# Even mixer of a hybrid trunk: order of normalised rows, Silus, taps and stack evictions

### Which function is being tuned?

```python
def even_mixer(h, hist_a, hist_b, w_in, conv_a_w, conv_a_b, ln_a_g, ln_a_b, conv_b_w, w_out):
    z = h @ w_in
    a_val, a_gate, b_x, b_b, b_c = jnp.split(
        z, [D_A, 2 * D_A, 2 * D_A + D_B, 2 * D_A + 2 * D_B], axis=-1)
    a = a_val * jax.nn.sigmoid(a_gate)
    a_ext = jnp.concatenate([hist_a, a], axis=1)
    a = causal_dwconv(a_ext, conv_a_w) + conv_a_b          # 31 taps
    a = jax.nn.silu(layernorm(a, ln_a_g, ln_a_b))
    bx = b_c * b_x
    b_ext = jnp.concatenate([hist_b, bx], axis=1)
    b = b_b * causal_dwconv(b_ext, conv_b_w)               # 3 taps
    y = jnp.concatenate([a, b], axis=-1) @ w_out
    return y, a_ext[:, -(CONV_A - 1):], b_ext[:, -(CONV_B - 1):]
...
        h = modulate(rmsnorm(x, norm_g[l, 0]), sh1, sc1)
        x = x + g1[:, None, :] * y
        h = modulate(rmsnorm(x, norm_g[l, 1]), sh2, sc2)
        x = x + g2[:, None, :] * (jnp.square(jax.nn.relu(h @ w_ff1[l])) @ w_ff2[l])
```

### What was edited?

On TensorE, the first group of the output projection waits for each chunk of `mo` ahead of the matmul that reads it, where it waited for all eight ahead of the first. On VectorE, `short_conv` is split into the product (`mix`), the taps and the carry; for group 3 the first segment's `ln_apply` comes after two products, ahead of all taps, and the first segment's gate ahead of the last segment's taps. ScalarE runs the first segment's Silus after the first taps of two segments; in block 0 the third segment's first tap follows them. For group 1, the evictions of the next stack come ahead of the taps on both engines.

```diff
-        def gemm(b, wt, oc, s, key, src, nk=KC, hni=None):
+        def gemm(b, wt, oc, s, key, src, nk=KC, hni=None, mixer=None):
...
+                if mixer is not None:
+                    pe.wait_ge(*at("mo" if mixer % 2 == 0 and k < 4 else "mo2", b, mixer, s, k))
                 mm = pe.matmul(t[:, 0:n], wt[:, k, oc * 128:(oc + 1) * 128], src[:, k, o:o + n],
                                start=(k == 0), stop=(k == nk - 1))
...
                     for oc in range(4):
-                        if g == 0 and oc == 0:
-                            for k in range(KC):
-                                pe.wait_ge(*at("mo" if l % 2 == 0 and k < 4 else "mo2", b, l, s, k))
-                        gemm(b, wslot("out", b, l, g), oc, s, ("out", b, l, s, 4 * g + oc), src)
+                        gemm(b, wslot("out", b, l, g), oc, s, ("out", b, l, s, 4 * g + oc), src,
+                             mixer=l if g == 0 and oc == 0 else None)
...
             for s in segs(b):
+                stacked(b, l, 2, s)
                 tap0(b, l, 1, s)
-                stacked(b, l, 2, s)
...
-            for s in segs(b):
-                tap0(b, l, 3, s)
+            tap0(b, l, 3, 0)
+            tap0(b, l, 3, 1)
             silu(b, l, 0)
+            if b == 0:
+                tap0(b, l, 3, 2)
...
+        def carry_bx(b, l, j):
+
+            dve.tensor_copy(out=carry_b[l // 2][:, j, :], in_=bxe[:, PB:PB + 2]).then_inc(*inc("bcarried", b, l, j))
+
-        def short_conv(b, l, j, s):
+        def mix(b, l, j, s):
...
+        def short_conv(b, l, j, s):
+            mix(b, l, j, s)
             if s > 0:
                 taps(b, l, j, s - 1)
             if s == LAST[b]:
                 taps(b, l, j, s)
-                dve.tensor_copy(out=carry_b[e][:, j, :], in_=bxe[:, PB:PB + 2]).then_inc(*inc("bcarried", b, l, j))
+                carry_bx(b, l, j)
...
             for s in segs(b):
-                short_conv(b, l, 1, s)
+                mix(b, l, 1, s)
                 stacked(b, l, 2, s)
+            for s in segs(b):
+                taps(b, l, 1, s)
+            carry_bx(b, l, 1)
...
-            for s in segs(b):
-                short_conv(b, l, 3, s)
+            mix(b, l, 3, 0)
+            mix(b, l, 3, 1)
             ln_apply(b, l, 0)
-            for s in segs(b):
+            taps(b, l, 3, 0)
+            if b == 0:
+                mix(b, l, 3, 2)
+                taps(b, l, 3, 1)
+            gate_b(b, l, 3, 0)
+            taps(b, l, 3, LAST[b])
+            carry_bx(b, l, 3)
+            for s in range(1, len(segs(b))):
                 gate_b(b, l, 3, s)
```

### What does the profiler show before the change?

One profiled execution on the slowest core, in us unless ns is written; L12 is line 12 of the kernel. 1 busy time (PEld: TensorE's weight loads), 2 busy tenths in 40 slices (PEclk: granted clock), 3 DMA queues, 4 the chain that ended last, 5 costly groups with the idle time before them and its releaser, 6 DMA issues.

```text
span 3154.9 us, 52629 instructions; the slowest of 8 cores (3144.2 to 3154.9 us)
## 1 busy us (share of the span) xinstructions
PE 2955.5 (94%) x19120; PEld 1544.8 (49%) x19120; DVE 1369.8 (43%) x2545; ACT 1147.8 (36%) x2057; POOL 228.1 (7%) x435
## 2 busy tenths in 40 slices
PE   3889999899999899999999889999999989999997
PEld 1555664556655466545655334444444334444443
DVE  2565415753145643276423464136422564146422
ACT  3455304442044632155323353134412353134411
POOL 1020101000000100010000010001000010000000
PEclk9999999999999999999999999999999999999999
DMA  9556873378732388543337634344443234444441
GB/s 190 97 95 103 146 125 63 61 117 134 119 60 49 49 134 138 83 82 58 77 55 150 138 61 84 71 83 77 77 81 67 42 61 84 78 76 83 72 81 54
DMA packets 53354, 280.27 MB, mean 89 GB/s; under 512 B 7888, under 2 KB 14464, under 8 KB 23920
## 3 DMA queue, kind: packets, MB, share of 16 engines
q0 software_dynamic: 36944, 250.56, 46.8%
q1 hardware_dynamic: 16160, 26.34, 3.5%
HBM read 506.72 MB, written 13.24 MB: 165 GB/s over the span
## 4 chain that ended last, share of the span: by engine, by line
PE 83%; DVE 6%; issue 4%; ACT 4%; DMA 2%; POOL 0%; DVEq 0%; ACTq 0%; SPq 0%; POOLq 0%
PE ps L415 76%; PE ps L375 2%; PE ps L471 2%; DVE tmpn L953 1%; PE ps L448 1%; DMA ring<-w_ada 1%; DMA C<-bs 1%; ACT h L699 1%; PE ps L400 1%; DVE x L982 1%; DVE tmpn L1236 0%; DVE cb L1022 0%; DVE x L1284 0%; PE ps L594 0%; ACT vnb L832 0%
## 5 line engine op out<-in xcount | busy, mean ns | idle before, releaser
L415 PE MATMUL ps<-h,ring 128*128 128x384 bf16 (+1 forms) x7360 | 1407.9, 351 | 26.1 <-DVE aext L1096 12.8
L415 PEld LDWEIGHTS ps<-h,ring 128*128 128x128 bf16 x7360 | 718.5, 99 | 670.0 <-issue 66.5
L415 PE MATMUL ps<-fbuf,wide 128*128 128x384 bf16 (+1 forms) x5120 | 966.1, 347 | 0.1
L415 PEld LDWEIGHTS ps<-fbuf,wide 128*128 128x128 bf16 x5120 | 499.4, 98 | 441.4 <-issue 1.9
L1257 DVE TENSOR_TENSOR fbuf<-tmpw 128x384 bf16<-128x384 f32 (+1 forms) x640 | 396.4, 623 | 512.0 <-ACT tmpw L871 511.9
L667 ACT ACTIVATE sq<-x 128x384 bf16<-128x384 f32 (+1 forms) x344 | 191.0, 561 | 982.6 <-DVE x L982 950.7
L871 ACT ACTIVATE tmpw<-ps 128x384 f32<-128x384 f32 (+1 forms) x640 | 339.3, 533 | 562.8 <-PE ps L415 559.3
L982 DVE SCALAR_TENSOR_TENSOR x<-ps,modsP,x 128x256 f32<-128x256 f32 (+2 forms) x320 | 203.5, 641 | 683.3 <-PE ps L415 683.3
L699 ACT ACTIVATE h<-tmpn,modsP 128x512 bf16<-128x512 f32 (+2 forms) x320 | 191.2, 634 | 53.1 <-DVE tmpn L953 51.0
L953 DVE SCALAR_TENSOR_TENSOR tmpn<-x,modsP,rs 128x384 f32<-128x384 f32 (+2 forms) x304 | 180.7, 635 | 67.2 <-ACT rs L675 50.2
L415 PE MATMUL ps<-mo,ring 128*128 128x384 bf16 (+1 forms) x640 | 138.2, 364 | 34.4 <-ACT mo L760 33.2
(11 more groups left out here) (128 smaller groups left out, 1541.1 us busy)
## 6 DMA issues: line engine op xcount, KB each, us to landing
ring<-w_ff POOLq DMA_DIRECT2D x64, 1024.0 KB, 10.7
wide<-w_ff POOLq DMA_DIRECT2D x64, 1024.0 KB, 10.1
ring<-w_ada POOLq DMA_DIRECT2D x48, 1024.0 KB, 10.7
ring<-w_even POOLq DMA_DIRECT2D x28, 1024.0 KB, 11.7
ring<-w_odd POOLq DMA_DIRECT2D x24, 1024.0 KB, 10.1
x<-x_b POOLq DMA_DIRECT2D x3, 1536.0 KB, 38.8
y_b<-x SPq DMA_DIRECT2D x3, 1536.0 KB, 9.9
xahead<-x_b POOLq DMA_DIRECT2D x4, 1024.0 KB, 7.9
```

What stands on the lines that cost most here:

```text
L415: mm = pe.matmul(t[:, 0:n], wt[:, k, oc * 128:(oc + 1) * 128], src[:, k, o:o + n], start=(k == 0), stop=(k == nk - 1))
```

### How long did it take before?

| what | before |
|---|---|
| median of 3 runs | 3149.63 us (3149.16 to 3150.84) |
| the profiled execution | 3156.51 us, span 3154.9 us on core 5 |
| TensorE matmul busy | 2955.5 us (94%) |
| VectorE busy | 1369.8 us (43%) |
| ScalarE busy | 1147.8 us (36%) |
| GpSimd busy | 228.1 us (7%) |
| mean granted TensorE clock | 0.983 on core 5 |

### What did the forecast say?

TensorE was taken to bound the kernel, so only its waits could give time back. 10 us (second block), 4 us (first block) and 5 us (stack evictions) sum to 19 us: 3131 us, range 3121 to 3142.

### What happened to the run time?

Change in run time: -0.71%.

The changed kernel takes 3129.63 us (median; four of its five executions lie at 3127.05 to 3131.12 us) against 3149.64 us before, a ratio of 0.9929 (95% interval 0.9917 to 0.9942): about 20 us, or 0.6 to 0.8%, faster.

What follows compares the result with a forecast made beforehand.

Steps and rivals of the forecast that it cites:

- 14 us at the last stage of the mixer: Last group up to the output projection, even layers: earlier normalisation gives 10 us in the second block, 4 us in the first.
- 5 us at the stack evictions: Stack evictions put ahead of the taps: saves 5 us of TensorE's waits, since delayed gates may be waited for a little.
- most of the 7.5 us, say 5 us: TensorE's four waits for VectorE's stack evictions, 7.5 us in all, longest 3.2 us: about 5 us comes back.
- the forecast's first step: Whole kernel: TensorE bounds it, so only its waits can give time back; no arithmetic is added or removed.
- VectorE's chain up to the first residual: Second block: taps, gates and second segment's normalisation still precede the first residuals, so these end only about 2 us earlier.
- The other side: Statistics matmuls take over the wait; delayed taps cost 3 us per even layer against 1.5 us saved: 3156 us; slower 0.04.

### Why was the prediction right, and which of its terms were not?

The time was forecast as 3131 us, 19 us faster, from 14 us at the last stage of the mixer and 5 us at the stack evictions. It came out at 3129.63 us, 20 us faster (ratio 0.9929, 0.9917 to 0.9942). The direction and the sum held; the terms were almost the other way round. That two errors cancelled to within 2 us is luck.

**The main cause is the stack evictions.** With them alone moved ahead of the taps the kernel took 3133.6 to 3136.5 us in its lowest executions, against 3149.4 to 3150.9 us of the kernel before run beside it (ratio 0.9949, 0.9913 to 0.9985). The stage between the long convolution's second and third group fell from 20.2 to 14.4 us in one layer of the second block, from 18.5 to 14.4 us in the other, and by 3.4 us in each layer of the first. The step "most of the 7.5 us, say 5 us" read one line of the wait table, that of VectorE's evictions. ScalarE evicts three of each five pieces of the same stacks, and its lines in the same table had 5.2 and 1.5 us more. With VectorE's evictions alone moved, the stage gained 4.7 and 3.0 us in the second block and only 0.7 us a layer in the first; the rest needed ScalarE's as well. Nor does a wait always end with its own length: behind a 3.21 us wait the granted clock was 0.66 over 5 us, that is, partly at 1.2 of 2.4 GHz, and 16 matmuls took 5.30 us, which take 3.62 us at the full clock. The Trainium skill (TensorE: Matmul & The Clock Gate, What's actually happening) names these two levels and says that the clock is at the lower one after an idle stretch; this trace agrees in part, since slow matmuls followed 12 of the 16 waits of 3.2 us before and not the other four. So the forecast's first step, that only TensorE's waits can give time back, left out the slow matmuls behind them.

**The last stage: the mechanism was right, the size under half.** The forecast was that the first segment's multiplications start 5.6 us earlier and the projection follows, but that the first statistics matmul, which needs the first residual, holds part of it back; 5 us in each layer of the second block and 2 us in each of the first. Measured in the changed kernel, from the end of the input projection to the second statistics matmul: 2.6 and 4.1 us in the second block, 0.7 us gained and 1.6 us lost in the first; 5.8 us of the 14. The multiplications did start right behind the second product, and TensorE's gap ahead of the projection fell from 8.66 to 1.45 us; then the statistics matmul waited 2.62 us, with slow matmuls behind it. The forecast had VectorE's chain up to the first residual end about 2 us earlier; counted from the second product it ended at 12.2 us, and at 11.7 us before (second block, second layer). What the forecast missed is that the early multiplications run while GpSimd is still subtracting the mean of the second segment: four took 5.25 us, not the 2.49 us of the row that the sum was based on, where GpSimd had finished. With GpSimd's subtraction cut to 32 columns they took 2.49 us again and the stage in the second block fell from 14.7 and 14.5 to 10.6 us. With the first three residuals put ahead of the second segment's multiplications the stage fell to 10.6 us as well, and the kernel by about 8 us more, to 3119.9 to 3122.4 us. So in the second block the early start was lost only through both together, a longer VectorE chain and a residual at its end; taking away either gives it back. In the first block, with two more segments to normalise, the same reordering only moved the wait from the first to the fourth statistics matmul. That the chunkwise waits of the projection give nothing is shown too: with all waits ahead of the first matmul the lowest executions took 3126.3 and 3127.6 us, and the stage was 13.6 to 14.8 us, against 14.5 to 16.0 us with chunkwise waits. By the time, the last group's order alone gave little (lowest execution 3147.1 us, against 3149.4 us before); behind the stack evictions it gave some 6 to 8 us more, and why the two differ is open.

**The first layer gained nothing.** The forecast gave it a share of each term. From the first convolution matmuls to the end of the output projection that layer takes 133.4 us before and 133.6 us after. Its stack stage did fall by 3.4 us, but right behind it TensorE then ran out of weights for the conditioning matmuls (L400) that only this layer's mixer carries:

```profile
165.29 0.51 PE L400 MATMUL ps<-ring,cT 128*32 128x128 bf16 x23
...
167.56 0.33 PE L400 MATMUL ps<-ring,cT 128*32 128x128 bf16 x9 [1.77 <-issue]
```

The transfer of these weights, issued at 148.81, landed 18.7 us later, at 167.5, where the wait ends. Before, it was issued at 145.82 and landed 18.3 us later, at 164.1, ahead of the matmuls at 165.73. With the stack evictions alone moved, TensorE waited there too (3.7 us on core 5), with the last group's order alone it did not. So of the 3.4 us some 1.8 us went into waiting for the weights.

The rest went in the last stage, which grew from 15.9 to 17.5 us: the first residual came no earlier (12.1 us behind the end of the input projection before, 12.3 us after), and the matmuls behind the statistics matmul's wait were slow. There TensorE also waited for the last pair of L400, 0.63 us before and 2.82 us after:

```profile
203.91 0.71 PE L400 MATMUL ps<-ring,cT 128*32 128x128 bf16 x32 [0.63 <-DVE bxe L1046]
```

```profile
206.30 0.55 DVE L1053 TENSOR_TENSOR bxe<-ps,tmpw 128x384 f32<-128x384 f32 x1
...
206.99 0.63 PE L400 MATMUL ps<-ring,cT 128*32 128x128 bf16 x32 [2.82 <-DVE bxe L1053]
```

That one is made by the change itself: these matmuls reuse a PSUM bank that VectorE's third product reads, and the new order puts this product behind the first segment's multiplications and taps, at 206.30 instead of 203.22.

The three other even layers gained 3.7, 8.2 and 7.6 us, 19.5 us in all. Core 6's own span fell by 23.6 us, so some 4 us lie outside these layers and are not accounted for.

**The other side did not come.** The feared loss, gates and the next convolution held up by delayed taps, is not there: the time from the third to the fourth convolution group is 14.3 us in the second block and 17.7 us in the first block's second layer, before and after; in the first layer it grew by 1.8 us, by the wait for weights. TensorE does wait 3.6 us in all for gated chunks in the new projection, but the statistics matmul behind them waits for its square all the same.

### What carries over to other kernels?

Add up all lines of a wait table that name the same waiting matmul, whichever engine released it, and look for slow matmuls behind each wait, which follow some waits and not others; one line of the table is not the price. When work is moved earlier, look at what runs beside it in its new place: its duration in the old place holds only where the neighbours are the same. And where a start is pulled forward, follow the next thing that the bottleneck engine needs; here the projection's start was freed by 7 us, and the residual at the end of VectorE's queue kept about half of that.

### What did the runs show of the hardware?

VectorE's multiplications and GpSimd's subtractions, each with two float32 inputs in SBUF, slow one another here. GpSimd's subtractions in the changed kernel, block 1's second even layer:

```profile
2512.31 1.27 POOL L1395 TENSOR_TENSOR acc<-acc,mean 128x512 f32<-128x512 f32 x1
...
2513.54 1.28 POOL L1395 TENSOR_TENSOR acc<-acc,mean 128x512 f32<-128x512 f32 x1
...
2516.46 1.71 POOL L1395 TENSOR_TENSOR acc<-acc,mean 128x512 f32<-128x512 f32 x1
```

And VectorE's four multiplications in the same stretch (minimum, median and maximum ns):

```profile
L1077 DVE TENSOR_TENSOR acc<-acc,rstd x4: 679/1519/1759, 2514.1 to 2518.6; 128x512 f32<-128x512 f32 x4
```

The fastest, 679 ns, began at 2518.6, after GpSimd had ended at 2518.17; those before it took up to 1759 ns. GpSimd's subtractions took 1.27 us ahead of the multiplications and 1.7 us beside them. Those shown are the second segment's; GpSimd had finished the first segment's before 2513.54, so it was not their result that VectorE waited for. The wait shows as a longer busy time, not as idle time. The Trainium skill (SBUF — State Buffer, Who interferes with whom) says that a VectorE instruction with two SBUF inputs contends with a GpSimd instruction that reads SBUF; the run with GpSimd's work narrowed agrees, with 2.49 us for the four.
